# Turning the retention heads by DMA instead of on TensorE, with four changes of order around it

**Trace summary.** How to read it: one execution, slowest core, us unless ns; L and a number is a source line. 1 busy time by engine, 2 the same in 40 slices (tenths; PEclk the granted TensorE clock), 3 DMA queues, 4 the chain that set the end, 5 groups by cost and what they waited for, 6 DMA issues and landing times.

```text
span 3107.7 us, 48158 instructions; the slowest of 8 cores (3100.4 to 3107.7 us)
## 1 busy us (share of the span) xinstructions
PE 2943.5 (95%) x15264; PEld 1417.8 (46%) x15264; DVE 1748.1 (56%) x3650; ACT 1024.6 (33%) x1584; POOL 566.0 (18%) x821
## 2 busy tenths in 40 slices
PE   4695999999999999999999999999999999999996
PEld 2242454544444444444544444454444444444453
DVE  3243556464764646466574655646476464646655
ACT  1121333333334233333333333333333423333331
POOL 2011203030130302113030120302013030211302
PEclk9897999999999999999999999999999999999998
DMA  9899666665765666676675666566576666667652
GB/s 223 177 203 224 176 202 176 192 189 168 207 195 184 190 181 175 182 207 176 184 201 170 187 176 205 176 189 193 168 208 188 185 190 182 179 177 208 175 159 94
DMA packets 222775, 576.82 MB, mean 186 GB/s; under 512 B 141250, under 2 KB 141250, under 8 KB 170180
## 3 DMA queue, kind: packets, MB, share of 16 engines
q1 hardware_dynamic: 207268, 510.26, 57.1%
q0 software_dynamic: 15264, 63.48, 9.3%
HBM read 512.37 MB, written 58.72 MB: 184 GB/s over the span
## 4 chain that ended last, share of the span: by engine, by line
PE 90%; DMA 5%; DVE 2%; issue 1%; SPq 1%; POOL 0%; DVEq 0%; ACT 0%; POOLq 0%; ACTq 0%
PE bank L340 40%; PE bank L332 28%; PE bank L433 7%; PE bank L413 6%; PE bank L346 2%; DMA ring<-wall 2%; PE bank L439 2%; DMA cpk<-cpack 1%; DMA wsc<-ring 1%; PE bank L370 1%; PE bank L371 1%; PE bank L379 1%; SPq L1031 1%; DMA hT<-Hp 1%; PE bank L474 1%
## 5 line engine op out<-in xcount | busy, mean ns | idle before, releaser
L332 PE MATMUL bank<-ring,hT 128*128 128x512 bf16 x4096 | 899.7, 380 | 43.7 <-DVE gu L707 43.2
L340 PE MATMUL bank<-hT,ring 128*128 128x512 bf16 x4096 | 902.4, 379 | 0.9 <-DMA ring<-wall 0.9
L332 PEld LDWEIGHTS bank<-ring,hT 128*128 128x128 bf16 x4096 | 399.5, 98 | 523.8 <-issue 49.8
L340 PEld LDWEIGHTS bank<-hT,ring 128*128 128x128 bf16 x4096 | 398.1, 98 | 470.3 <-issue 1.4
L533 ACT ACTIVATE junk<-Xr 128x1024 bf16<-128x1024 f32 x128 | 135.0, 1055 | 531.8 <-DVE Xr L798 452.6
L980 POOL TENSOR_TENSOR st_rs<-st_rs,mh 128x4 f32<-128x4 f32 x64 | 64.8, 1012 | 1104.9 <-DVE st_rs L744 1104.9
L714 DVE TENSOR_TENSOR Bp<-bank,cpk 128x512 bf16<-128x512 f32 x64 | 43.9, 686 | 380.4 <-PE bank L356 380.4
L413 PE MATMUL bank<-ring,mergedT 128*128 128x512 bf16 x1024 | 236.6, 385 | 22.3 <-DMA ring<-wall 17.7
L340 PE MATMUL bank<-gu,ring 128*128 128x512 bf16 x1024 | 238.3, 381 | 6.0 <-DMA ring<-wall 4.3
L433 PE MATMUL bank<-ring,h1T 128*128 128x512 bf16 x1024 | 241.9, 379 | 0.0
L340 PE MATMUL bank<-retT,ring 128*128 128x512 bf16 x1024 | 234.8, 380 | 0.0
(11 more groups left out here) (83 smaller groups left out, 3228.3 us busy)
## 6 DMA issues: line engine op xcount, KB each, us to landing
ring<-wsc SPq DMA_DIRECT2D x360, 1024.0 KB, 7.3
Fp<-x SPq DMA_DIRECT2D x64, 512.0 KB, 12.2
Xr<-x SPq DMA_DIRECT2D x64, 512.0 KB, 10.6
out<-Xr POOLq DMA_DIRECT2D x64, 512.0 KB, 7.7
ring<-wall POOLq DMA_DIRECT2D x24, 1024.0 KB, 20.8
wsc<-ring SPq DMA_DIRECT2D x24, 1024.0 KB, 16.3
cs<-cstab SPq DMA_DIRECT2D x16, 384.0 KB, 8.7
pT_sb<-pT POOLq DMA_DIRECT2D x16, 256.0 KB, 4.2
```

The source lines that it names most:

```text
L332: ins = h.matmul(o, lhsT=hv[:, kt, chunk(c)], rhs=w[:, kt, :], start=(kt == 0), stop=(kt == 7))
L340: ins = h.matmul(o, lhsT=w[:, kt, chunk(m)], rhs=src[:, kt, :], start=(kt == 0), stop=(kt == 7))
```

**Starting point.**

| what | value |
|---|---|
| time, median of 3 runs (lowest, highest) | 3113.61 us (3111.44, 3465.3) |
| profiled execution, its time / its span | 3109.23 us / 3107.7 us |
| spans of the 8 cores | 3100.4 to 3107.7 us |
| TensorE (PE) busy | 2943.5 us, 95% |
| VectorE (DVE) / ScalarE (ACT) / GpSimd (POOL) busy | 1748.1 / 1024.6 / 566.0 us |
| PE busy, tenths in the first 8 of 40 slices (77.7 us each) | 4 6 9 5 9 9 9 9 |
| DMA engines busy, tenths in the first 8 slices | 9 8 9 9 6 6 6 7 |
| all transposes on PE (L346), 8 for each chunk turned | x1056, 82.4 us |

**Task.**

```python
def retention(q, k, v):                    # per head, chunks of 128 positions
    scores = einsum('bnihd,bnjhd->bnhij', qc, kc) * decay_in
    inner = einsum('bnhij,bnjhe->bnihe', scores, vc)
    kv = einsum('bnjhd,bnjhe->nbhde', kc * zeta, vc)
    _, prev = lax.scan(lambda state, kv_n: (kv_n + chunk_decay * state, state), 0, kv)
    cross = einsum('bnihd,nbhde->bnihe', qc * xi, prev)
    return inner + cross

h = rms_norm(x, g_mixer)
q, k, v, ret_gate, su, sv, sgu_gate, merge_ret, merge_sgu = split(h @ w_in)   # 1024 -> 8192
ret = unit_norm(retention(rotary(q), rotary(k), v)) * silu(ret_gate)          # norm per head
sgu = gelu(su) * (ws_causal @ unit_norm(gelu(sv)) + bs) * silu(sgu_gate)      # mixing in a chunk
merged = sigmoid(merge_ret) * (ret @ w_ret_out) + sigmoid(merge_sgu) * (sgu @ w_sgu_out)
x = x + merged @ w_out
x = x + sigmoid(rms_norm(x, g_ple) @ w_ple_gate) * (p @ w_ple_proj)
return rms_norm(x, g_final)
```

**Change tried.**

- The heads of chunks 0 to 2 are turned by a DMA transpose on SyncE's queue (`turn_rn`) instead of by 8 transposes on TensorE and an eviction on ScalarE; chunk 3 stays as it was. In SyncE's queue turn c stands behind the load of weight block 17 + c.
- VectorE's four products of q with xi (`qx`) stand behind the eight mixing evictions, not ahead of them.
- The first chunk's w_out product opens both halves together: 7 merged tiles for each half, then the last merged tile for each.
- In supertile 0 the turns of q and k, and those of the next h, stand ahead of more of the stores of weight copies.
- With three transposes fewer per supertile, the list that hands out PSUM banks moves by three places per supertile.

```diff
--- before.py
+++ after.py
@@ -85,8 +85,6 @@
             out.append((("rr", s, c, 1), 2 + 2 * (c % 2)))
             take(("rk", s, c, 0))
             take(("rk", s, c, 1))
-            if c >= 1:
-                take(("rt", s, c - 1))
             which, d0 = MG_PLAN[c]
             for m in range(4):
                 take(("mg", s, which, d0 + m))
@@ -217,6 +215,8 @@
         p_in = sem("p_in")
 
         tr_q, tr_h = sems("tr_q", 4), sems("tr_h", 4)
+
+        tr_r = sems("tr_r", 3)
         cs_in = sems("cs_in", 2)
         ring_in = sems("ring_in", NRING)
         ring_cast = sems("ring_cast", NRING)
@@ -396,21 +396,30 @@
                 if dt % 4 == 0:
                     h.wait_ge(*slot_in(s, b))
                 if dt == MERGE_ORDER[0]:
-                    for c in range(NCH):
-                        h.wait_ge(*evac("rt", s, c))
+                    for c in range(NCH - 1):
+                        h.wait_ge(tr_r[c], 16 * (s + 1))
+                    h.wait_ge(*evac("rt", s, NCH - 1))
                 projT(("or", s, dt), retT, b, dt % 4)
 
             def d_st(s, c):
+                if c == 0:
+                    for hf in range(2):
+                        h.wait_ge(*slot_in(s, B_WO + hf))
+                    o = [claim("d", s, c, 0), claim("d", s, c, 1)]
+
+                    for hf, tiles in ((0, MERGE_ORDER[:7]), (1, MERGE_ORDER[:7]), (0, MERGE_ORDER[7:]), (1, MERGE_ORDER[7:])):
+                        for kt in tiles:
+                            if hf == 0:
+                                h.wait_ge(*evac("or", s, kt))
+                            ins = h.matmul(o[hf], lhsT=mergedT[:, kt, chunk(c)], rhs=blk(B_WO + hf)[:, kt, :],
+                                           start=(kt == MERGE_ORDER[0]), stop=(kt == MERGE_ORDER[7]))
+                        if tiles == MERGE_ORDER[7:]:
+                            done(ins, "d", s, c, hf)
+                    return
                 for hf in range(2):
-                    w = blk(B_WO + hf)
-                    if c == 0:
-                        h.wait_ge(*slot_in(s, B_WO + hf))
                     o = claim("d", s, c, hf)
                     for i, kt in enumerate(MERGE_ORDER):
-                        if c == 0 and hf == 0:
-
-                            h.wait_ge(*evac("or", s, kt))
-                        ins = h.matmul(o, lhsT=mergedT[:, kt, chunk(c)], rhs=w[:, kt, :], start=(i == 0), stop=(i == 7))
+                        ins = h.matmul(o, lhsT=mergedT[:, kt, chunk(c)], rhs=blk(B_WO + hf)[:, kt, :], start=(i == 0), stop=(i == 7))
                     done(ins, "d", s, c, hf)
 
             def d_tr(s, c):
@@ -492,8 +501,6 @@
                     if c + 1 < NCH:
                         ret_s(s, c + 1)
                     ret_a(s, c)
-                    if c >= 1:
-                        ret_t(s, c - 1)
                     which, d0 = MG_PLAN[c]
                     b = (B_MR0, B_MS0, B_MR1, B_MS1)[c]
                     h.wait_ge(*slot_in(s, b))
@@ -542,6 +549,8 @@
                 if s > 0:
 
                     h.wait_ge(*full("rt", s - 1, 3))
+                    if c == 1 or c == 3:
+                        h.wait_ge(tr_r[(c + 1) // 2], 16 * s)
                 h.activation(out=hp_h(s, c), in_=Fp[:, c], func=AF.Copy, scale=st_a[:, c, 1:2]).then_inc(a_h, 1)
 
             def est(s, c):
@@ -746,6 +753,9 @@
                 h.wait_ge(ret_rstd, i + 1)
                 for hd in range(4):
                     hs = slice(hd * 256, (hd + 1) * 256)
+                    if c == 3 and hd == 0:
+
+                        h.wait_ge(tr_r[0], 16 * (s + 1))
                     ins = h.tensor_scalar(out=hp_rgs(s, c)[:, hs], in0=rg[:, c, hs], scalar1=st_rs[:, c, 4 + hd:5 + hd], scalar2=None,
                                           op0=ALU.mult)
                 ins.then_inc(rgs_done, 1)
@@ -861,10 +871,10 @@
                     sv(s, c)
                 for dt in range(8):
                     sg(s, dt)
-                for c in range(NCH):
-                    qx(s, c)
                 for dt in range(8):
                     mix(s, dt)
+                for c in range(NCH):
+                    qx(s, c)
                 ret_s(s, 0)
                 for c in range(NCH):
                     if c + 1 < NCH:
@@ -1024,6 +1034,13 @@
                 h.wait_ge(a_h, 4 * s + c + 1)
                 h.dma_start_transpose(out=hTv(s)[:, :, chunk(c)], in_=hp_h(s, c)).then_inc(tr_h[c], 16)
 
+            def turn_rn(s, c):
+                if s > 0 and c == 0:
+                    h.wait_ge(*full("or", s - 1, 3))
+                for j in range(2):
+                    h.wait_ge(*evac("rr", s, c, j))
+                h.dma_start_transpose(out=retT[:, :, chunk(c)], in_=hp_rn(s, c)).then_inc(tr_r[c], 16)
+
             def turn_qk(s, c):
                 if s > 0 and c == 0:
                     h.wait_ge(*full("rr", s - 1, 3, 1))
@@ -1058,21 +1075,25 @@
             h.dma_start(out=cpk[:], in_=cpack_d[:, :]).then_inc(cpk_in, 16)
             release(NRING)
             for s in range(nst):
-                release(5)
+
+                release(2 if s == 0 else 5)
                 for c in range(NCH):
                     turn_qk(s, c)
-                release(7)
+                release(10 if s == 0 else 7)
                 if s + 1 < nst:
                     for c in range(NCH):
                         load_x(s + 1, c)
-                release(4)
+                release(1)
+                for c in range(NCH - 1):
+                    release(1)
+                    turn_rn(s, c)
                 for c in range(NCH):
                     load_xr(s, c)
-                release(2)
+                release(0 if s == 0 else 2)
                 if s + 1 < nst:
                     for c in range(NCH):
                         turn_h(s + 1, c)
-                release(6)
+                release(8 if s == 0 else 6)
             for c in range(NCH):
                 h.wait_ge(xr_out[c], 16 * nst)
```

More of the change, by code:

```diff
@@ L863, in _ @@
                     sg(s, dt)
+                for dt in range(8):
+                    mix(s, dt)
                 for c in range(NCH):
                     qx(s, c)
-                for dt in range(8):
-                    mix(s, dt)
                 ret_s(s, 0)
```

**Effect.** New time over old: 0.9917, so faster.

The changed kernel takes 0.9917 of the time of the kernel before, with a 95% interval of 0.9893 to 0.9941: 3087 us against 3112.96 us, 26 us less, within 2%, and the interval is clear of 1. (Runs in which one die was held at a lower clock are left out of the ratio, so the plain median of four runs, 3182.88 us, says nothing here.) The profiled execution took 3082.8 us.

The account below looks back on a forecast made before the run. TensorE, busy 2943.5 of 3107.7 us, was taken to set the end. The sum was 3113.6 - 21.6 - 13.3 - 4.6 - 12 + 10 + 5 = 3077 us, range 3050 to 3112.

Parts of the forecast that it names:

- the edit as 13.3 us: Fifteen waits of the v projection for the mixing products, caused by VectorE's xi products standing first, go: 13.3 us gained.
- The turns' saving, 21.6 us: TensorE no longer turns three chunks' heads in each of 16 supertiles, at 0.45 us each: 21.6 us gained.
- The wait for the third turn, charged at 10 us: In every supertile the third DMA turn mostly just lands before retT is read; charged 0.6 us each, 10 us.
- The rival that I feared: Third turn lands 5 us too late in each supertile, costing 80 us: 3147 us; slower by over 2% had chance 0.05.
- The banks, charged at 5 us: PSUM banks now rotate differently: 5 us charged against the gains.
- Supertile 0, forecast at 12 us: In the first supertile, with DMA engines at 0.8 to 0.9 or more, 12 us of the 49 are won.
- the 49 us of waits: First supertile's single TensorE waits: 29.9 us of the v projection and 19.0 us for the turns of h.
- The wait for the last merged tile, 4.6 us: TensorE's wait in the w_out product goes, as it has the second half's seven tiles to do: 4.6 us gained.

**Why the prediction was right, and where its steps missed.**

The forecast was 3077 us, range 3050 to 3112, most likely within 2%. Measured were 0.9917 of the time before, 3087 us. The total and the range hold; half of its steps do not, and the total came out partly by luck, as misses of both signs cancelled.

- **Main cause.** What made the kernel faster is VectorE's order: the eight mixing evictions now stand ahead of the four xi products, so the banks of PSUM for v come free without a wait. With that edit alone on the kernel before, the ratio was 0.9942 (0.9923 to 0.9961), 18 of the 26 us, and a supertile behind the first fell from 184.32 to 183.27 us. With that edit alone taken back from the changed kernel, 12.9 to 14.7 us of waits came back on each core and a later supertile took 184.07 and 184.20 instead of 183.33 us on the two cores at full clock; the ratio of 0.9996 (0.998 to 1.0013) says more than that, but six of the eight cores of its profile stood at a granted clock of 0.81 for part of supertile 0. The prediction had the edit as 13.3 us; it measured 1.05 us times 15, 16 us, behind supertile 0.
- **The turns' saving, 21.6 us.** The term was right, but it is not a gain of this kernel. With the turns back on TensorE and all else kept, the ratio was 0.9924 against 0.9917, and a later supertile took 182.89 against 183.33 us. The saving is real all the same: with the third turn issued one load earlier, TensorE was busy 2717.67 us in the fifteen later supertiles, against 2740.02 us with the turns on TensorE (both on cores at full clock), and a later supertile took 181.94 us. The waits that the DMA turns bring gave it back.
- **The wait for the third turn, charged at 10 us: mis-sized.** It was 15.2 to 18.5 us behind supertile 0 on seven cores and 12.5 us on the slowest. I had taken the landing time from the four turns of q and k of one supertile (median 5.3 us, at most 7.4), which stand among other transfers; the turns of heads took 6.6 us in the median and up to 9.8 us on core 0, and there was 6.8 us for the third one, not 7.4. With the third turn moved ahead of the 1 MB load this wait vanished. The rival that I feared, a turn 5 us late in every supertile, did not come: the longest wait was 4.4 us and the mean 0.8 to 1.2 us.
- **The banks, charged at 5 us: mis-sized.** They were 10.5 us, 7.0 in four supertiles on the retention results and 3.5 in four others on the gate's eviction. The change hands out three banks fewer per supertile, so that the first tiles of the output projection fall in turn on each bank, in some supertiles on one that the last chunk's results still hold. With the bank numbers of before restored, the waits on the gate's eviction went and those on the results fell to 4.6 us, but 7.2 us of new ones on the score evictions came.
- **No term for the clock.** On seven cores a wait of 2.0 to 4.4 us was now and then followed by a stretch at half clock, in which matmuls start 0.43 instead of 0.215 us apart; together 1.5 to 4.4 us a core behind supertile 0. The slowest core had none.
- **Supertile 0, forecast at 12 us: right in kind, wrong in place.** I argued that DMA saturation would eat most of the 49 us of waits, and that the third turn would be the one held up. On the median core 16.4 us were won, on the slowest 4.3 (317.0 to 312.7 us). The largest new wait is from the first turn of heads, not the third: it stands behind the copy of block 17 while VectorE needs its source buffer for chunk 3, which cost VectorE 30.2 us on core 3 and TensorE 25.4 us. But TensorE had this wait on all eight cores (25.4 to 33.5 us, core 3 the least), and with the turns on TensorE it was gone, yet supertile 0 still ended at 294.8 to 307.1 us on the four cores at full clock; so it does not set the end. What core 3 had more of is the wait of the v and the gate projection for weights: 29.7 us against 10.7 to 18.6 us, just after four turns of q and k that took 50.64 us to issue there and 26.43 to 37.44 us on the others. Why that core alone met this is open.
- **The wait for the last merged tile, 4.6 us.** With both halves of the w_out product opened together the wait is gone from the trace. In the kernel with the turns back on TensorE, a later supertile takes 182.89 us (182.79 on the cores at full clock) against 183.27 us with xi alone on the kernel before; that difference of 0.4 to 0.5 us, 6 to 7 us in fifteen, is somewhat more than the 0.3 us forecast, but no run had this edit alone.

The sum was 10 us too good. On the slowest core of the profile, the later supertiles gave 15 x (184.32 - 182.87) = 22 us where the terms had 24.5 (39.5 of gains less 15 of charges): xi and the w_out halves brought 4 to 5 us more than forecast, the banks cost 5.5 and the third turn 2.5 us more. That these nearly cancel is luck. Supertile 0 gave 4 us where the terms had 12. On the median core it is the other way about, 15 us and 16 us. The net of the turns by DMA behind supertile 0 is 15 x 0.44 = 7 us lost, where the prediction's terms had 21.6 - 10 - 5 = 7 us won.

VectorE and SyncE in the changed kernel, core 3, show the first supertile's new wait. VectorE's waits (us, times, longest), then SyncE's queue:

```profile
DVE Hp L759 <- DMA retT<-Hp: 30.2, 1, 30.2
```

```profile
205.70 9.25 SPq L1062 DMA_DIRECT2D wsc<-ring  x2
215.11 18.73 SPq L1042 DMA_TRANSPOSE retT<-Hp  x1
233.97 2.05 SPq L1062 DMA_DIRECT2D wsc<-ring  x1
```

The first turn is issued only at 215.11, after two copies, and its issue alone takes 18.73 us among the casting loads (20.69 to 24.91 us on the other cores). The Trainium skill ("DMA: Bandwidth & Descriptors", section "DMA Transpose (X-bar)") says that the plain DMA transpose can be issued from SyncE and ScalarE only. This kernel puts all its 172 turns in SyncE's queue, the same that issues 384 weight transfers, and no run here tried another.

**What to carry to other kernels.**

Work taken off the bounding engine counts only if the substitute lands before that engine asks for it: find the last event that lets the substitute start, and the first instruction that reads it, and compare their distance with the slowest landing, not the median, and with one measured among the same neighbours in the queue. Here one load too many ahead of the third turn made the difference between 183.33 and 181.94 us a supertile, with 182.89 us for no DMA turns at all. Look for small reorderings on the engine that frees the bounding engine's buffers: four products of 0.7 us in the wrong place cost 1.05 us a supertile, while taking 24 transposes off TensorE earned nothing as placed. Where a start-up stage differs from core to core, judge it by the slowest core: 16 us won on the median core were 4 us of the metric. And compare the granted clock of the cores before a ratio is put down to an edit.

**What the runs showed of the hardware.**

**A wait of a few us can cost more than itself.** PE of the changed kernel, core 0, second supertile:

```profile
427.64 1.89 PE L340 MATMUL bank<-gu,ring 128*128 128x512 bf16 x8
432.86 3.49 PE L340 MATMUL bank<-retT,ring 128*128 128x512 bf16 x8 [3.33 <-DMA retT<-Hp]
436.18 1.89 PE L340 MATMUL bank<-gu,ring 128*128 128x512 bf16 x8
```

```profile
433.00:438.00 5.00, 5.00 (x17) 1.90 (x16) 1.38 (x2) 4.83 (x6) 1.23 (x3) 0.69 1.00 358
```

Behind a wait of 3.33 us eight matmuls take 3.49 instead of 1.89 us: the granted clock of the stretch is 0.69, since TensorE runs at 1.2 instead of 2.4 GHz for a part of it. The wait cost 3.33 us and the clock another 1.6. It is not so each time: behind the wait of 2.84 us in the next supertile eight matmuls took 1.89 us.

**DMA transposes among casting loads: the same work, far slower on one core than on another.** In the changed kernel the four turns of q and k of supertile 0 took 50.64 us to issue on core 3 and 33.92 us on core 5:

```profile
75.27 50.64 SPq L1048 DMA_TRANSPOSE qkT<-Hp  x4
```

```profile
76.41 33.92 SPq L1048 DMA_TRANSPOSE qkT<-Hp  x4
```

and the windows, core 3 first, show about the same DMA share with less than half of the bytes moved:

```profile
80.00:120.00 40.00, 27.90 (x154) 13.51 (x151) 17.81 (x36) 10.13 (x16) 3.76 (x6) 0.91 1.09 96
```

```profile
80.00:120.00 40.00, 37.57 (x199) 17.86 (x198) 20.37 (x40) 12.70 (x21) 4.29 (x7) 1.00 1.05 210
```

In the third supertile of the kernel before, with no casting loads about, four such turns took 8.75 us to issue:

```profile
542.14 8.75 SPq L1031 DMA_TRANSPOSE qkT<-Hp  x4
```

All eight cores had the mix of turns and casting loads in this window and seven of them moved 163 to 243 GB/s, so the mix alone does not explain the 96 GB/s. The Trainium skill ("HBM Reference", section "Specifications (TRN2)") says that the two cores of a pair share the bandwidth of their memory. If neighbours by number are the pairs, a shared limit does not explain it either: cores 2 and 3 together moved 339 GB/s, while the other three pairs moved 392 to 412 GB/s. With the third turn ahead of the load it was the same: core 4 at 90 GB/s and core 5 at 269 made 359 GB/s, while cores 2 and 3 moved 493 GB/s in the same 60 us. The share was 1.02 or more on every core in the first window, so the packets filled the engines' time everywhere; why those of one core moved so few bytes stays open.
